# First mixer of a two-layer diffusion step: weight tiles in another order, modulation quads spread between other matmuls

**Profile.** One profiled execution on the slowest core, in us unless ns is written; L12 is line 12 of the kernel. 1 busy time (PEld: TensorE's weight loads), 2 busy tenths in 40 slices (PEclk: granted clock), 3 DMA queues, 4 the chain that ended last, 5 costly groups with the idle time before them and its releaser, 6 DMA issues. The chain is left out here.

```text
span 1543.9 us, 41473 instructions
## 1 busy us (share of the span) xinstructions
PE 1415.9 (92%) x17824; PEld 901.9 (58%) x17824; DVE 554.5 (36%) x1405; ACT 514.2 (33%) x1161; POOL 319.4 (21%) x348
## 2 busy tenths in 40 slices
PE   6998998889999999799998898898888889999997
PEld 3655754465555555355557777777754655555553
DVE  2162211441211112631416667776624421112116
ACT  2453312221211121301236776766432221112112
POOL 0054200020000001010056766666510200000010
PEclk9999998999999999799999999999999999999999
DMA  9449466459999999304200000000023689999991
GB/s 390 176 164 406 181 245 274 154 228 384 375 369 371 382 377 396 145 5 187 82 2 5 6 5 6 7 6 6 6 112 123 234 341 375 379 374 376 372 386 71
DMA packets 54325, 327.53 MB, mean 212 GB/s; under 512 B 6710, under 2 KB 10294, under 8 KB 19256
## 3 DMA queue, kind: packets, MB, share of 16 engines
q1 hardware_dynamic: 44720, 292.67, 49.2%
q0 software_dynamic: 5248, 19.01, 3.2%
q10 hardware_dynamic: 4232, 14.04, 2.3%
HBM read 303.53 MB, written 22.16 MB: 211 GB/s over the span
## 5 line engine op out<-in xcount | busy, mean ns | idle before, releaser
L1585 PE MATMUL ps<-ring,arena 128*64 128x256 f32 x2048 | 242.4, 384 | 6.3 <-ACT arena L1700 5.2
L1585 PEld LDWEIGHTS ps<-ring,arena 128*64 128x64 f32 x2048 | 141.8, 137 | 96.5 <-issue 35.4
L1595 PE MATMUL ps<-ring,arena 128*32 128x128 f32 x4096 | 131.8, 275 | 0.0
L1789 DVE TENSOR_TENSOR arena<-arena,ps 64x256 f32<-64x256 f32 (+1 forms) x128 | 40.6, 358 | 250.3 <-ACT arena L1706 250.3
L1621 PE MATMUL ps<-ring,arena 128*64 128x512 f32 x512 | 129.8, 605 | 0.0
L1705 ACT ACTIVATE arena<-ps 64x256 f32<-64x256 f32 x64 | 24.1, 377 | 306.8 <-PE ps L1585 306.8
L1595 PEld LDWEIGHTS ps<-ring,arena 128*32 128x32 f32 x4096 | 106.0, 110 | 26.2 <-issue 24.9
L1839 POOL DMA_INDIRECT arena<-moe_rows,arena x12 | 11.4, 954 | 526.1 <-DMA moe_rows<-arena 523.0
L1713 ACT ACTIVATE arena<-ps 32x256 f32<-32x256 f32 x128 | 47.8, 374 | 160.3 <-PE ps L1621 159.2
L1804 DVE COPY arena<-ps 64x512 f32<-64x512 f32 x64 | 44.0, 688 | 109.0 <-PE ps L1621 108.3
L352 PE MATMUL ps<-ring,arena 128*32 128x256 f32 x768 | 53.8, 420 | 21.0 <-DMA ring<-wstream 20.1
(11 more groups left out here) (360 smaller groups left out, 2482.3 us busy)
## 6 DMA issues: line engine op xcount, KB each, us to landing
ring<-wstream SPq DMA_DIRECT2D x268, 1024.0 KB, 7.7
moe_rows<-arena ACTq DMA_DIRECT2D x28, 384.0 KB, 7.3
arena<-moe_tokens POOLq DMA_DIRECT2D x12, 512.0 KB, 6.8
arena<-wfirst SPq DMA_DIRECT2D x3, 1024.0 KB, 17.5
moe_rows<-arena ACTq DMA_DIRECT2D x4, 512.0 KB
XT<-xT SPq DMA_DIRECT2D x2, 768.0 KB, 5.1
consts<-cst SPq DMA_DIRECT2D x1, 1488.0 KB, 23.6
yT<-HT SPq DMA_DIRECT2D x3, 384.0 KB, 3.2
```

Of the source, the lines that this page charges most:

```text
L1585: mm = pe.matmul(bank(h, 256)[HD * x:HD * x + HD], TOKE[:, k, 0:MANY], w[:, kk, x, :], start=k == 0, stop=k == KC - 1)
L1595: mm = pe.matmul(bank(2 + h, P)[FEW * x:FEW * x + FEW], TOKE[:, k, MANY:CAP], w[:, kk, x // 2, x % 2 * P:x % 2 * P + P], start=k == 0, sto ...
L1789: hid = dve.tensor_tensor(x, x, bank(b, GU - 256 if b > 1 else 256)[HD:P], ALU.mult)
```

**Starting point.**

| what | before |
|---|---|
| time, median of 3 | 1541.55 us (1535.62 to 1543.61) |
| the profiled execution: time, span | 1545.86 us, 1543.9 us |
| TensorE matmuls busy | 1415.9 us, 92% of the span |
| VectorE, ScalarE, GpSimd busy | 554.5, 514.2, 319.4 us |
| weight tiles | 268 of 1,024 KB, median 7.7 us from issue to landing |
| first mixer on TensorE | from the start to the output projection at 247.55 us |

**Reference program.**

```python
for l in range(DEPTH):
    sc1, scl1, gc1, sc2, scl2, gc2 = ada_mod(cond_ctx, ada_w[l], ada_b[l])   # silu(cond) @ (1024 x 6144)
    sl1, sll1, gl1, sl2, sll2, gl2 = ada_mod(c, ada_w[l], ada_b[l])
    hc = modulate(rmsnorm(xc, norm_mix[l]), sc1, scl1)
    hl = modulate(rmsnorm(xl, norm_mix[l]), sl1, sll1)
    ...
def even_mixer_lat(h, w_in, w_out, dec_w, dec_b, gla_norm, sink, rope, k_ctx, v_ctx, s_f0, s_b0):
    gq, gk, gv, gg, ld_f, ld_b, aq, ak, av = even_projections(h, w_in, dec_w, dec_b)
    o_gla, _, _ = gla_bidir(gq, gk, gv, ld_f, ld_b, s_f0, s_b0)
    o_att = window_attn_latent(apply_axial_rope(aq, rope), apply_axial_rope(ak, rope), av, ...)
    return even_output(o_gla, gg, o_att, gla_norm, w_out)   # rmsnorm(o_gla) * silu(gg), then @ w_out
```

**Change tried.** The order of the weight tiles is rewritten as a list of names, and the uses follow it. Quad 2 goes ahead of the attention value projection. In the attention loop there were four half columns of the queries and quads 2 to 6; now there are eight half columns (queries and the first two of four gate columns) and quads 3 to 5. Quads 6 and 7 stand between the matrices and the value rows, quads 8 to 10 between and beside the recurrence steps, and quad 11 alone comes at the end. The first two gate columns are stored plain by ScalarE, and one SiLU over both follows after the value rows. The bytes and the matmuls are the same. `ada_pe_tile`, `ada_act`, `ada_pe_turn` and `ada_dve` are not edited.

```diff
 N_OUT = 4
 N_MOE = NE * 6
-AT_ADA = 0
-AT_AQ1 = AT_ADA + QUAD * QUADS_NOW
-AT_AQ23 = AT_AQ1 + 1
-AT_QUADS = AT_AQ23 + 1
-LOOP_QUADS = (2, 3, 4, 5, 6)
-AT_GV = AT_QUADS + QUAD * len(LOOP_QUADS)
-AT_QUAD7 = AT_GV + 2
-AT_GG = AT_QUAD7 + QUAD
-AT_QUAD8 = AT_GG + 1
-AT_GG2 = AT_QUAD8 + QUAD
-AT_QUAD9 = AT_GG2 + 1
-AT_OUT = AT_QUAD9 + 3 * QUAD
+FRONT = ("q0", "q1", "q2", "AQ1", "q3", "AQ23", "q4", "q5a", "GG", "q5b", "q6", "q7a", "GV", "GV2", "q7b", "q8", "q9",
+         "GG2", "q10", "q11")
+
+
...
+    return at, n
+
+
+FRONT_AT, AT_OUT = front_tiles()
+AT_AQ1, AT_AQ23, AT_GV, AT_GG, AT_GG2 = (FRONT_AT[name] for name in ("AQ1", "AQ23", "GV", "GG", "GG2"))
...
-        IN_AK, IN_AQ0, IN_GQ, IN_GK, IN_LR, IN_AV, IN_AQ1, IN_AQ2, IN_AQ3, IN_GV, IN_GG = 1, 2, 3, 5, 7, 8, 9, 10, 11, 12, 18
+        IN_AK, IN_AQ0, IN_GQ, IN_GK, IN_LR, IN_AV, IN_AQ1, IN_AQ2, IN_AQ3, IN_G0, IN_GV, IN_GG = 1, 2, 3, 5, 7, 8, 9, 10, 11, 12, 14, 20
...
-                stream(sp, AT_QUAD7 + 1)
+                stream(sp, ada_tile(5, QUAD - 1) + RING)
...
+                def quad(q, js=(0, 1, 2, 3), used=0):
+                    for j in js:
+                        ada_pe_tile(pe, q, j, used=used if j == js[0] else 0)
+
+                FIRST_K, LAST_K = range(4), range(4, KC)
...
+                pe.wait_ge(s_ev, IN_LR)
+                quad(2)
                 tile_in(pe, AT_AQ1)
                 w = tile(AT_AQ1, k=KC, c=256)
...
-                pe.wait_ge(s_ev, IN_LR)
+                ada_pe_turn(pe, 2)
                 for u in range(4):
...
-                    if u >= 6 and u % 2 == 0:
-                        ada_pe_turn(pe, LOOP_QUADS[(u - 6) // 2])
+                    if u in (4, 10):
+                        ada_pe_turn(pe, 3 if u == 4 else 4)
                     if u >= 2:
                         mix(u - 2)
                     if u == 0:
                         permute(3)
                         tile_in(pe, AT_AQ23)
                         pe.wait_ge(s_ev, IN_AV)
-                        column(1, AT_AQ23, 0, range(4), used=1)
+                        column(1, AT_AQ23, 0, FIRST_K, used=1)
                     if u == 1:
-                        column(1, AT_AQ23, 0, range(4, KC))
+                        column(1, AT_AQ23, 0, LAST_K)
                     if u == 2:
+                        quad(3, (0, 1))
+                    if u == 3:
+                        quad(3, (2, 3))
+                        permute(4)
+                    if u == 4:
                         pe.wait_ge(s_rr, 4)
-                        column(0, AT_AQ23, 1, range(4))
-                    if u == 3:
-                        column(0, AT_AQ23, 1, range(4, KC))
-                        permute(4)
+                        column(0, AT_AQ23, 1, FIRST_K)
                     if u == 5:
+                        column(0, AT_AQ23, 1, LAST_K)
+                    if u == 6:
+                        quad(4, (0, 1), used=1)
+                    if u == 7:
                         permute(5)
-                    if u >= 4:
-                        q, late = LOOP_QUADS[(u - 4) // 2], (u - 4) % 2
-                        ada_pe_tile(pe, q, 2 * late, used=1 if u == 4 else 0)
-                        ada_pe_tile(pe, q, 2 * late + 1)
+                        tile_in(pe, AT_GG)
+                        pe.wait_ge(s_rr, 5)
+                        column(1, AT_GG, 0, FIRST_K)
+                    if u == 8:
+                        column(1, AT_GG, 0, LAST_K)
+                    if u == 9:
+                        quad(4, (2, 3))
+                    if u == 10:
+                        pe.wait_ge(s_rr, 6)
+                        column(0, AT_GG, 1, FIRST_K)
+                    if u == 11:
+                        quad(5, (0, 1))
+                    if u == 12:
+                        column(0, AT_GG, 1, LAST_K)
+                    if u == 13:
+                        quad(5, (2, 3), used=1)
...
                 def values(i):
                     b = 1 - i % 2
-                    if i < 2:
-                        pe.wait_ge(s_rr, 5 + i)
-                    else:
-                        pe.wait_ge(s_ev, IN_GV + i - 2)
+                    pe.wait_ge(s_ev, IN_GV + i - 2)
...
                 matrices(0, 0)
-                ada_pe_turn(pe, LOOP_QUADS[-1])
+                ada_pe_turn(pe, 5)
+                quad(6, (0, 1))
+                matrices(0, 1)
                 values(0)
-                matrices(0, 1)
+                matrices(1, 0)
+                quad(6, (2, 3))
+                matrices(1, 1)
                 values(1)
-                matrices(1, 0)
+                ada_pe_turn(pe, 6)
                 values(2)
-                matrices(1, 1)
-                for i in range(3, NCH):
-                    values(i)
+                quad(7, (0, 1))
+                values(3)
+                values(4)
+                values(5)
+                quad(7, (2, 3), used=2)
 
                 def gates(m):
-                    pe.wait_ge(s_ev, (IN_GV + 5, IN_GV + 5, IN_GG, IN_GG + 1)[m])
-                    at = (AT_GG, AT_GG2)[m // 2]
-                    if m % 2 == 0:
-                        tile_in(pe, at)
-                    column(m % 2, at, m % 2, range(KC))
-
-                def quad(q):
-                    for j in range(QUAD):
-                        ada_pe_tile(pe, q, j, used={7: 2, 8: 1, 9: 1}.get(q, 0) if j == 0 else 0)
+                    pe.wait_ge(s_ev, IN_GV + m + 2)
+                    if m == 2:
+                        tile_in(pe, AT_GG2)
+                    column((m + 1) % 2, AT_GG2, m % 2, range(KC))
...
-                quad(7)
                 step(0)
-                gates(0)
                 ada_pe_turn(pe, 7)
+                quad(8)
                 step(1)
-                gates(1)
-                quad(8)
-                step(2)
                 gates(2)
                 ada_pe_turn(pe, 8)
+                quad(9, (0, 1))
+                step(2)
+                quad(9, (2, 3))
+                gates(3)
+                ada_pe_turn(pe, 9)
+                quad(10, (0, 1), used=1)
                 step(3)
-                gates(3)
-                for q in (9, 10, 11):
-                    quad(q)
-                    ada_pe_turn(pe, q)
+                quad(10, (2, 3))
+                ada_pe_turn(pe, 10)
+                quad(11)
+                ada_pe_turn(pe, 11)
...
                 rotate(1)
+                ada_dve(dve, 2)
                 rotate(2)
...
-                        ada_dve(dve, LOOP_QUADS[(u - 6) // 2])
+                    if u in (4, 10):
+                        ada_dve(dve, 3 if u == 4 else 4)
...
-                    if u == 6:
+                    if u == 8:
                         rotate(5)
...
-                        ada_dve(dve, LOOP_QUADS[-1])
+                        ada_dve(dve, 5)
+                ada_dve(dve, 6)
...
-                    if s in (0, 2):
-                        ada_dve(dve, 7 + s // 2)
+                    if s < 2:
+                        ada_dve(dve, 7 + s)
...
+                ada_act(act, 2)
                 stored(IN_AV, VR, bank(1).rearrange("p (a d) -> p a d", d=P))
...
-                    if u == 3:
+                    if u == 5:
                         stored(IN_AQ3, AQ[:, 3, :], bank(0), scale=HD ** -0.5)
...
-                    if u >= 5 and u % 2 == 1:
-                        ada_act(act, LOOP_QUADS[(u - 5) // 2])
+                    if u in (3, 9, 13):
+                        ada_act(act, {3: 3, 9: 4, 13: 5}[u])
+                    if u in (9, 13):
+                        m = (u - 9) // 4
+                        stored(IN_G0 + m, SG[:, m, :], bank(1 - m))
...
                 turned_keys(0)
+                turned_keys(1)
                 value_rows(0)
-                turned_keys(1)
-                value_rows(1)
                 turned_keys(2)
-                value_rows(2)
+                ada_act(act, 6)
                 turned_keys(3)
-                for i in range(3, NCH):
+                for i in range(1, NCH):
                     value_rows(i)
+                ada_act(act, 7)
+                act_o(act.activation(SG[:, 0:2, :].rearrange("p h t -> p (h t)"), SG[:, 0:2, :].rearrange("p h t -> p (h t)"),
+                                     ACT.Silu))
...
-                    stored(IN_GG + m, SG[:, m, :], bank(m % 2), func=ACT.Silu)
+                    stored(IN_GG + m - 2, SG[:, m, :], bank((m + 1) % 2), func=ACT.Silu)
 
                 decayed(0)
-                ada_act(act, 7)
                 outs(0)
                 decayed(1)
-                gated(0)
+                ada_act(act, 8)
                 outs(1)
                 decayed(2)
-                gated(1)
-                ada_act(act, 8)
+                gated(2)
                 outs(2)
-                gated(2)
+                ada_act(act, 9)
+                gated(3)
                 outs(3)
-                gated(3)
-                for q in (9, 10, 11):
```

(35 more changed lines are left out.)

**After the run.** The kernel now needs 1.0% more time.

The changed kernel takes 1558.26 us (median of 4, 1555.80 to 1558.45) where the kernel before takes 1542.58 us: a ratio of 1.0101, 95% interval 1.0078 to 1.0123. It is slower by some 15.7 us. The profiled execution took 1555.80 us, its span is 1554.0 us.

What follows compares the result with a forecast made beforehand. TensorE was taken to set the pace except at two waits for weights. Savings of 9 + 2 + 1.7 + 4, about 17 us, less new waits left about 13.5 us: 1528 us, between 1518 and 1538.

Steps and rivals of the forecast that it cites:

- The claim that the ring is full for long stretches: Before and between TensorE's two waiting places, the ring was said to be full, leaving transfers room; no separate size.
- 1 us for late tiles: At the second gate tile and the last quad, a late tile or two was to cost 1 us.
- About 9 us of the quads' waits and 2 us of the value rows': Up to 400 us, TensorE's waits for weight tiles were to shrink by these amounts.
- 1.7 us were to come from the slow value row: End of the attention loop: the first value row, 5.36 us against 3.67 for a later one, was to save 1.7 us.
- some 4 us from the last tiles and the columns behind them: At the last quads, where the granted clock is low, tiles and following columns were to save some 4 us.
- New waits for other engines: Quads 6 and 8, straight after a turn, were to wait for VectorE, about 0.5 to 1 us each.
- The attention loop's waits for GpSimd: The loop's first units lose filler, so these waits, 4.0 us in all, may grow by 1 us.
- The strongest way to the other side: Attention chain paces the loop, quad 8 stalls and last tiles are late: some 15 us come back, 1543 us.

**Why the prediction was wrong: slower by 15.7 us, not faster by 13.5.**

**The main cause.** The new order makes TensorE wait longer for weight tiles, because three tiles (the first gate tile in the attention loop, the second of the two value tiles and the second gate tile) are used too soon after the release that lets their transfer start. Waits for tiles in the first mixer are 21.1 us for 11.1, and slow matmuls behind them cost 6.2 us for 4.9: 11.3 of the 12.7 us by which the mixer is longer. With three quarters of each transfer left out in both orders, the difference that remains puts the share of late tiles at 9.8 us and that of the new sequence of work at 2.9. With the first gate column moved one unit of the attention loop later and the first value row behind two more groups of matrices and half a quad (a quad is four tiles of modulation weights), the mixer was 8.2 us shorter than with neither and the kernel took 1545.0 us, a ratio of 1.002 to the kernel before; with neither the kernel took 1558.3, a ratio of 1.010.

**The claim that the ring is full for long stretches, so that the transfers have room and are only bunched.** This is the step that failed. The room is there (over 20 us the transfers run for 0.32 to 0.48 of the windows with the long waits), but a transfer can't use it: tile n starts when tile n - 6 is released, not when the stream is idle. The new order made new bunches: five tiles were asked for within 6.2 us right before the value row, and the transfers then ran without a pause (1.01 from 158 to 168 us) while TensorE waited. The prediction took the idle time of the stream as something the new order would draw on, and gave no time of release for any column or value tile. It allowed 1 us for late tiles, at the second gate tile and the last quad. The gate tile in the loop, issued at 115.7 us and wanted at 118.9, cost 4.8 us; the value tile, issued at 158.8 and wanted at 159.5, cost 10.1; the second gate tile cost 2.9.

**About 9 us of the quads' waits and 2 us of the value rows' were to go.** The quads' waits fell from 9.1 to 3.2 us, so the change does what it was meant to do there, by two thirds. The last quad still waits 3.2 us for its tiles where the last three quads waited 5.8: its four tiles are issued only from 243.0 to 245.3 us, behind the second gate column, and the last takes 11.2 us to land. With the gate column and the value row moved as above these 3.2 us stayed, so they don't come from the late tiles ahead. The value rows' 2.0 us turned into 10.1. With three quarters of each of these transfers left out the old order reached what was hoped for: no waits for tiles, and a mixer 18.3 us shorter. The room was worth that much; this reordering doesn't take it.

**1.7 us were to come from the slow value row, some 4 us from the last tiles and the columns behind them.** The last tiles are at full speed now (1.07 us each, 1.9 before; the granted clock there was 0.52 before and is 1.00), which gives 3.2 of the 4 us; the first column of the output projection behind them takes 7.09 us as before. But slow matmuls moved with the waits, to the three new places, and cost 6.2 us; the clock in the 20 us with the 10.1 us wait was 0.74. The trace agrees here with the Trainium skill, "TensorE: Matmul & The Clock Gate", section "HAM oscillation — how this bites in real kernels", which tells of short groups of matmuls that start at the low clock after each wait for a transfer.

**New waits for other engines.** Quad 6, right behind the two transposes that end quad 5, waits 0.31 us and quad 8 1.27, foreseen as 0.5 to 1 us each; for quad 8 VectorE's addition, which it waits for, ran at 208.93 us, right behind the updates of the recurrence. Three more quads wait 0.3 us each in the same way, which the prediction left out: 2.5 us in all, 0.8 before. The attention loop's waits for GpSimd were to grow by 1 us from 4.0; they are 3.7. So the half columns in the loop brought no new wait for GpSimd; in halves, columns and quads take about 1 us longer, by the estimate from the traces with cut transfers.

**The strongest way to the other side** gave 1543 us, by a loop paced by its attention chain and late tiles at the end. It named the wrong place: the loop was not paced by its chain, and the late tiles are in the middle.

What stays open: about 1 us of the 2.9 us by which the new order is longer in the mixer when transfers are cut to a quarter; and the 3 us between the 12.7 us of the mixer and the 15.7 us of the medians. From the start of the output projection to the end the seven traced executions take 1292 to 1297 us, the changed kernel 1293.7 and the kernel before 1296.4, and neither order of work is the longer one throughout, so the traces show no cost of the change there.

**What to carry to other kernels.**

In a ring of N slots with releases in order, write for each tile two times, the release of tile n - N and the first use of tile n, and let the difference be larger than the way from issue to landing plus what is queued ahead (here 3 to 4 us for a quarter tile, 8 to 10.6 us for 1 MB tiles whose release came in a bunch). Here the ring had six slots. A tile whose uses are spread over a long stretch also holds its slot for as long, and the tile six places behind it can't be asked for: the gate tile held its slot for 28 us. A stream that is idle half the time doesn't help a tile whose release comes late, and an order of work that spreads one kind of tile evenly can put another kind right behind its release. The Trainium skill, "DMA: Bandwidth & Descriptors", section "Rules for kernel authors", says to issue a transfer early and wait for it late; in a ring the issue is as early as the release six places ahead, and in this trace the value tile had 0.7 us between the two.

A tile that is used ahead of its place in the stream pays for its neighbours too: the value tiles stood behind four tiles of quads that were wanted only later, and all were transferred first. That another place of these tiles in the stream would help was not tried.

**What the runs showed of the hardware that was not expected.**

With a quarter of the bytes the tiles issued from 140 to 180 us still took 3.0 to 3.9 us from issue to landing, where whole tiles with little queued ahead took 4.8 us: a quarter of the bytes is not a quarter of the time, and so 2.9 us of the value tile's wait stayed.

The 32 matmuls of the first columns, which no experiment touches, took 12.25 us in some executions (12.09 in one) and 10.56 us in others, with no wait among them: from 22 to 35 us TensorE's granted clock was 0.87 in the changed kernel and 1.00 with both moves. A mark on the timeline of one execution carries that difference of 1.7 us along; a stretch between two marks doesn't.
